# An encoder layer in f32 on eight cores: gate biases as rows, TensorE warmed, residuals on TensorE, last chunks in pieces, one table transfer, and the mixing of x in three products of rounded parts

## The diff under test

- The gate biases come as rows, spread over the partitions by three products of TensorE at the start. A gate block then gets its bias and its tanh where it lies, with no fold. The three branches are merged as rows too; only the merged rows are folded, two folds where there were six. Of 28 such folds 18 stay.
- Three products on zeroed data run on TensorE ahead of everything.
- `pT` and the rows of x are each split into a part rounded to the F32R type and a rest; `mix_x` adds three products of F32R parts in place of one f32 product.
- ALPHA times the residual is added by a product with a scaled identity into the bank of the output projection, or of the MLP; the layer norm reads that bank. The first norm's input is doubled, with 4 EPS.
- The last two chunks are loaded in four pieces each.
- xo, the table and lambda come in one transfer. The transposes of x1 are two steps. There are 13 early slots, and six more open later.

```diff
-SLOTS = 14
+SLOTS = 13
...
-OPENED_BY = [("scores", HEADS - 1)] * 4 + [("mix_x", 7)]
+OPENED_BY = [("scores", HEADS - 1)] * 4 + [("mix_x", 7)] * 2
...
-                if c == LAST:
-                    for k in range(2):
-                        sp.dma_start(tile(raw[SLOT[c]], k, D), tile(stream[c], k, D)).then_inc(end_ready[k], 16)
+                if chunk in ENDING:
+                    for k in range(KH):
+                        sp.dma_start(tile(raw[SLOT[c]], k), tile(stream[c], k)).then_inc(end_ready[ENDING.index(chunk)][k], 16)
                     continue
                 sp.dma_start(raw[SLOT[c]][:], stream[c]).then_inc(raw_ready[SLOT[c]], 16)
                 if c == FIRST:
+                    sp.dma_start(consts_sb[:], consts).then_inc(table_loaded, 16)
+                if c == FIRST + 1:
                     sp.dma_start(onehot_sb[:], bias_table).then_inc(onehot_loaded, 16)
-                    sp.dma_start(lam_sb[:], lam_p.to_broadcast([P, 4 * DK])).then_inc(lam_loaded, 16)
-                    sp.dma_start(table_sb[:], table).then_inc(table_loaded, 16)
-                if c == FIRST + 1:
-                    sp.dma_start(xo[:], xo_in).then_inc(xo_loaded, 16)
...
# ScalarE
+                elif kind == "stage" and s[1][:2] == "gl":
+                    n = int(s[1][2])
+                    wait_acc_read(act, s[1])
+                    act.activation(gate[:, n, :], gate[:, n, :], ACT.Tanh, scale=0.5).then_inc(gate_ready, 1)
...
+                    wait_turned(act, s)
+                    act.activation(pT_hi[:, :, i * T:(i + 1) * T], pT[:, :, i * T:(i + 1) * T], ACT.Copy).then_inc(p_hi_ready, 1)
+                elif kind == "x_turn":
+                    f = s[1]
+                    wait_turn(act, s)
+                    if f >= 2:
+                        act.wait_ge(part_done, mix_no["mix_x", f - 2] + 1)
+                    act.activation(x_rows_hi[f % 2][:].rearrange("p k d -> p (k d)"), bank(s)[:], ACT.Copy).then_inc(x_hi_ready, 1)
...
# VectorE
+                elif kind == "stage" and s[1][:2] == "gl":
+                    n = int(s[1][2])
+                    wait_chunk(dve, s[1], 1)
+                    dve.wait_ge(gate_rows_set, 3)
+                    dve.tensor_tensor(gate[:, n, :], acc_of(s[1])[:, 0:HB], gate[:, n, :], ALU.add).then_inc(acc_read(s[1]), 1)
...
-                    dve.tensor_copy(x_rows_sb[f % 2][:].rearrange("p k d -> p (k d)"), bank(s)[:]).then_inc(bank_free(s), 1)
+                    dve.wait_ge(x_hi_ready, f + 1)
+                    dve.tensor_tensor(x_rows_lo[f % 2][:].rearrange("p k d -> p (k d)"), bank(s)[:],
+                                      x_rows_hi[f % 2][:].rearrange("p k d -> p (k d)").bitcast(F32),
+                                      ALU.subtract).then_inc(bank_free(s), 1)
...
+                elif kind == "p_low":
+                    i = s[1]
+                    dve.wait_ge(p_hi_ready, i + 1)
+                    cols = slice(i * T, (i + 1) * T)
+                    dve.tensor_tensor(pT_lo[:, :, cols], pT[:, :, cols], pT_hi[:, :, cols].bitcast(F32),
+                                      ALU.subtract).then_inc(p_lo_ready, 1)
...
-                    dve.scalar_tensor_tensor(rows[:], rows[:], ALPHA, part[0][:], ALU.mult, ALU.add).then_inc(part_free[0], 1)
-                    dve.wait_ge(part_free[0], part_use(("lnrow", 0), 0) + 2)
-                    norm(1)
+                elif kind == "norm":
+                    wait_chunk(dve, *(("down7", 1) if s[1] else ("wo1", 1)))
+                    norm(s[1])
...
# TensorE
+            pe.wait_ge(idle_set, 1)
+            for _ in range(3):
+                pe.matmul(turn[1][:, 0:HB], es[3][:, 0:P], es[3][:, 0:HB], start=True, stop=True)
+
+            pe.wait_ge(gate_rows_loaded, 48)
+            for j in range(3):
+                g = gate_rows[32 * j:32 * j + 2, :]
+                mm = pe.matmul((acc + turn)[j][:], g[:, NB:NB + P], g[:, 0:NB], start=True, stop=True)
+            mm.then_inc(gate_rows_spread, 1)
...
                     for k in range(S // P):
-                        mm = pe.matmul(part[f % 4][:], x_rows_sb[f % 2][:, k, :], pT[:, k, :], start=k == 0, stop=k == S // P - 1)
+                        for lhs, rhs in ((hi, pT_hi), (hi, pT_lo), (low, pT_hi)):
+                            mm = pe.matmul(part[f % 4][:], lhs[:, k, :], rhs[:, k, :], start=k == 0 and lhs is hi and rhs is pT_hi,
+                                           stop=k == S // P - 1 and lhs is low)
...
+                elif kind == "residual":
+                    k = s[1]
+                    pe.wait_ge(alpha_set, k + 1)
+                    wait_part_read(pe, ("lnrow", k))
+                    if k:
+                        pe.wait_ge(x_ready, 4)
+                    else:
+                        pe.wait_ge(rows_loaded, 16)
+                    pe.matmul(part[k][:], alpha[:], rows[:], start=True, stop=False)
```

More of the change, by code:

```diff
@@ L61 @@
 chunk cb0 1; stage cb0; scores 0; scores 1; exp 0; exp 1
[L62 to L66, removed]
+chunk gl0 0; fold cb0; scale 0; scale 1
+chunk gl0 1; stage gl0; turn_p 0; p_low 0; turn_p 1; p_low 1
+chunk gl1 0; scores 2; scores 3; exp 2; exp 3
+chunk gl1 1; stage gl1; scale 2; scale 3
+chunk dk1 0; turn_p 2; p_low 2; turn_p 3; p_low 3; band 1; near cc1 0; near cc1 1
 chunk dk1 1; kT 4; kT 5; kT 6; kT 7; near ch1 0; near ch1 1
@@ L76 @@
 chunk gl2 0; fold cb1; scale 4; scale 5
[L77 to L84, removed]
+chunk gl2 1; stage gl2; turn_p 4; p_low 4; turn_p 5; p_low 5
+chunk mq0 0; scores 6; scores 7; exp 6; exp 7
+chunk mq0 1; stage mq0; scale 6; scale 7; x_turn 0
+chunk mq1 0; turn_p 6; p_low 6; turn_p 7; p_low 7; fold mq0
+chunk mq1 1; stage mq1; x_turn 1; mix_x 0
+chunk gl3 0; fold mq1; x_turn 2; mix_x 1
+chunk gl3 1; stage gl3; x_turn 3; mix_x 2; x_turn 4; mix_x 3
+chunk mk0 0; x_turn 5; mix_x 4
 chunk mk1 0; z_stage 0 0; x_turn 6; mix_x 5
@@ L89 @@
 chunk gl4 1; stage gl4; z_fold 1 1
-chunk gl5 0; fold gl4
+chunk gl5 0
 chunk gl5 1; stage gl5; m_scores 0
-chunk out0_0 0; fold gl5; m_scores 1
+chunk out0_0 0; m_scores 1
 chunk out0_0 1; stage out0_0; m_turn 0
-chunk out0_1 0; fold out0_0; m_turn 1; mem_turn 0
+chunk out0_1 0; m_turn 1; mem_turn 0
 chunk out0_1 1; stage out0_1
-chunk dv0 0; fold out0_1; mem_turn 1; mix_mem 0
+chunk dv0 0; mem_turn 1; mix_mem 0
 chunk dv1 0; mem_turn 2; mix_mem 1
@@ L105 @@
 chunk out1_0 1; stage out1_0
-chunk out1_1 0; fold out1_0
+chunk out1_1 0; pairs
 chunk out1_1 1; stage out1_1
-chunk out2_0 0; fold out1_1
+chunk out2_0 0; residual 0
 chunk out2_0 1; stage out2_0
 chunk out2_1 0; fold out2_0
-chunk out2_1 1; stage out2_1; ax; pairs
+chunk out2_1 1; stage out2_1
 chunk wo0 0; fold out2_1
@@ L118 @@
 chunk up1 0; fold up0
-chunk up1 1; stage up1
+chunk up1 1; stage up1; residual 1
 chunk down0 0; fold up1
@@ L146 @@
 chunk down7 0
[L147 removed]
+chunk down7 1; norm 1; lnstat 1
 """
@@ L165 @@
 assert sorted(W_CHUNKS) == sorted(s for s in CHUNKS if s[0] not in SPECIAL)
-ACC_BLOCKS = [s[0] for s in W_CHUNKS if s[1] == 0 and s[0][:2] not in ("dk", "mk") and s[0][:4] != "down" and s[0] != "wo1"]
+ACC_BLOCKS = [s[0] for s in W_CHUNKS if s[1] == 0 and s[0][:2] not in ("dk", "mk") and s[0][:4] != "down" and s[0][:2] != "wo"]
 ACC_NO = {b: i for i, b in enumerate(ACC_BLOCKS)}
 NEAR = [s[1:] for s in SCHEDULE if s[0] == "near"]
-STAGES = [s for s in SCHEDULE if s[0] == "z_stage" or s[0] == "stage" and ("fold", s[1]) in SCHEDULE]
+STAGES = [s for s in SCHEDULE if s[0] == "z_stage" or s[0] == "stage" and s[1][:3] != "out" and ("fold", s[1]) in SCHEDULE]
 STAGE_NO = {s: i for i, s in enumerate(STAGES)}
@@ L239, in at @@
             return nc.alloc_sbuf_tensor_at(name, shape, dt, offset=origin + int(kb * KB))
-        A = 8 * (SLOTS - 3)
-        slot_at = [8 * s for s in range(SLOTS - 3)] + [A + 72, A, A + 8]
+        A = 8 * (SLOTS - 2)
+        slot_at = [8 * s for s in range(SLOTS - 2)] + [A, A + 8]
         ym = at("ym", A, [P, KT, MEM_HEADS, T], F32)
@@ L302, in build @@
         raw = [at(f"raw{i}", kb, [P, CHUNK], F32) for i, kb in enumerate(slot_at)]
[L304 to L309, removed]
+        xo = consts_sb[:, 0:KT * TH].rearrange("p (k t) -> p k t", t=TH)
+        table_sb = consts_sb[:, KT * TH:KT * TH + 282]
+        lam_sb = consts_sb[:, KT * TH + 282:KT * TH + 282 + 4 * DK]
+        taps = table_sb[:, 0:24].rearrange("p (w c) -> p w c", w=3)
+        subln = table_sb[:, 24:25]
+        ident = table_sb[:, 25:153]
+        sides = table_sb[:, 153:281]
+        side_sign = table_sb[:, 281:282]
         signs = small[:, 53:55]
-        eps_col = small[:, 1:2]
+        eps_cols = small[:, 0:2]
+        eps_col = eps_cols[:, 1:2]
         lam_e = small[:, 2:4]
@@ L341, in build @@
         tile_ready = [[sem(f"tile_ready{c}_{k}") for k in range(KH)] for c in range(FIRST)]
-        end_ready = [sem(f"end_ready{k}") for k in range(2)]
+        end_ready = [[sem(f"end_ready{c}_{k}") for k in range(KH)] for c in range(2)]
```

(79 more changed lines are left out.)

124 lines of the change are left out of this document (66 added, 58 removed).

## The computation

```python
proj = x @ w_in                      # 10 groups of 1024 columns
c_h, c_b, c_c, dq, dk, dv, mq, gl = split(proj)
out_a = (c_b * depthwise_conv3(c_c * c_h)) @ w_conv_out
att = sum_k (softmax(q1 k1 + bias) - lam * softmax(q2 k2 + bias)) v     # 8 heads
out_b = (rms_norm(att) * subln_g * 0.2) @ w_diff_out
out_c = softmax(mq mk) mv @ w_mem_out                                    # 4 heads, mk, mv from mem
ga, gb, gc = split(sigmoid(gl + b_gate))
x = layer_norm(ALPHA * x + (ga * out_a + gb * out_b + gc * out_c) @ w_o)
x = layer_norm(ALPHA * x + square(relu(x @ w_mlp1)) @ w_mlp2)
```

## Where the time went without the edit

| what | value |
|---|---|
| time, median of 3 runs | 344.0 us (343.65 to 344.75) |
| time of the profiled execution | 343.49 us |
| span of its slowest core (core 7) | 341.7 us |
| spans of the 8 cores | 331.4 to 341.7 us |
| granted TensorE clock, cores 2 and 3; the six others | 0.98 to 0.99; 0.95 |
| granted clock of core 7 at 0 to 255, 255 to 300, 300 to 330 us | 1.00, 0.79, 0.81 |
| DMA share of core 7 at 20 to 190, 190 to 220, 255 to 300 us | 0.99 to 1.00, 0.96, 0.99 |
| moved by one core | 106.37 MB, mean 311 GB/s |

### Its profile

One profiled execution on the slowest core, in us unless ns is written; L12 is line 12 of the kernel. 1 busy time (PEld: TensorE's weight loads), 2 busy tenths in 40 slices (PEclk: granted clock), 3 DMA queues, 4 the chain that ended last, 5 costly groups with the idle time before them and its releaser, 6 DMA issues.

```text
span 341.7 us, 4535 instructions; the slowest of 8 cores (331.4 to 341.7 us)
## 1 busy us (share of the span) xinstructions
PE 317.4 (93%) x1880; PEld 167.2 (49%) x1880; DVE 102.3 (30%) x213; ACT 47.8 (14%) x112; POOL 5.0 (1%) x15
## 2 busy tenths in 40 slices
PE   0999989999998999999999999989995999999992
PEld 0434454554455555545545768845623544444430
DVE  0009795721968652111202122210213000000004
ACT  1000101510010332112121122213011000000000
POOL 0000100000000000000001000000000000000000
PEclk9999999999999999999999999999996888888886
DMA  7999999999999999999999999999999999999900
GB/s 134 296 345 280 309 287 364 329 339 350 342 347 323 339 347 340 333 333 334 347 340 340 327 320 302 328 323 332 343 337 345 345 337 350 343 332 307 332 17 31
DMA packets 16579, 106.37 MB, mean 311 GB/s; under 512 B 1984, under 2 KB 2496, under 8 KB 4272
## 3 DMA queue, kind: packets, MB, share of 16 engines
q1 hardware_dynamic: 16032, 104.74, 92.2%
q0 software_dynamic: 528, 1.35, 1.4%
HBM read 105.80 MB, written 0.28 MB: 310 GB/s over the span
## 4 chain that ended last, share of the span: by engine, by line
PE 84%; DVE 11%; DMA 2%; issue 2%; ACT 0%; DVEq 0%; SPq 0%
PE acc L840 32%; PE part L860 17%; PE part L840 12%; PE part L1039 8%; DVE near_ch L758 5%; PE turn L968 3%; PE part L1074 2%; PE turn L1055 2%; DMA raw<-stream 2%; PE turn L1019 1%; PE turn L1005 1%; DVE band L679 1%; PE turn L974 1%; PE turn L1029 1%; PE turn L1012 1%
## 5 line engine op out<-in xcount | busy, mean ns | idle before, releaser
L860 PE MATMUL part<-raw,raw 128*128 128x512 f32 x128 | 58.2, 614 | 8.2 <-DMA raw<-stream 8.2
L840 PE MATMUL acc<-raw,xo 128*64 128x256 f32 x512 | 60.1, 383 | 0.0
L840 PEld LDWEIGHTS acc<-raw,xo 128*64 128x64 f32 x512 | 34.8, 137 | 26.2 <-issue 10.8
L860 PEld LDWEIGHTS part<-raw,raw 128*128 128x128 f32 x128 | 24.9, 198 | 38.5 <-issue 38.4
L840 PE MATMUL acc<-raw,x 128*64 128x256 f32 x256 | 36.1, 446 | 0.7 <-issue 0.7
L840 PE MATMUL part<-raw,h 128*64 128x512 f32 x128 | 36.5, 704 | 0.0
L840 PEld LDWEIGHTS acc<-raw,x 128*64 128x64 f32 x256 | 21.6, 161 | 16.8 <-issue 7.1
L1039 PE MATMUL part<-pT,x_rows_sb 128*128 128x512 f32 x64 | 28.8, 592 | 0.0
L709 DVE TENSOR_SCALAR stage<-acc 128x256 f32<-128x256 f32 x8 | 3.4, 424 | 62.6 <-PE acc L840 62.6
L758 DVE SCALAR_TENSOR_TENSOR near_ch<-raw,xo,near_ch 128x512 f32<-128x512 f32 x28 | 18.7, 747 | 0.0
L758 DVE SCALAR_TENSOR_TENSOR near_cc<-raw,xo,near_cc 128x512 f32<-128x512 f32 x28 | 18.7, 741 | 0.0
(11 more groups left out here) (132 smaller groups left out, 248.9 us busy)
## 6 DMA issues: line engine op xcount, KB each, us to landing
raw<-stream SPq DMA_DIRECT2D x96, 1024.0 KB, 20.0
raw<-stream SPq DMA_DIRECT2D x8, 256.0 KB, 7.7
band<-bias_rows POOLq DMA_DIRECT2D x2, 512.0 KB, 14.3
raw<-stream SPq DMA_DIRECT2D x2, 512.0 KB, 28.8
xo<-xo SPq DMA_DIRECT2D x1, 264.0 KB, 14.9
rows<-x_rows POOLq DMA_DIRECT2D x1, 256.0 KB, 8.3
out<-rows SPq DMA_DIRECT2D x2, 128.0 KB, 1.8
table_sb<-table SPq DMA_DIRECT2D x1, 185.0 KB, 11.8
```

The source lines that it names most:

```text
L840: mm = pe.matmul(dst[a * T:(a + 1) * T], stationary[a], moving[a], start=start, stop=stop)
L860: mm = pe.matmul(part[f][:], w[:, cols], tile(raw[SLOT[CHUNK_NO["xT", half]]], k), start=half == 0 and k == 0, stop=half == 1 and k == KH - 1)
```

## Measured

The kernel now needs 3.2% less time.

| | before | after |
|---|---|---|
| time, median of 4 runs | 344.38 us (343.65 to 345.39) | 333.76 us (332.66, 333.18, 334.34; one of 366.99) |
| ratio after to before | | 0.9675, 95% interval 0.9618 to 0.9731 |
| span of the slowest core, profiled | 341.7 us | 331.4 us |
| last load lands, that core | about 325.5 us | about 321.5 us |
| last product ends, that core | 334.8 us | 325.2 us |

The ratio, and the ranges of runs further down, leave out runs like that of 366.99 us, in which the granted clock of two cores fell to 0.83. In many runs of either kernel some pairs of cores have a mean granted TensorE clock near 0.945 and the others one near 0.985. The kernel before needs about 341 us on the first sort and 334 on the second, the kernel after 331 and 329 to 330.5, so how much a run gains depends on the clock its cores were given. This matters for all that follows.

What follows compares the result with a forecast made beforehand. The prediction took loads and TensorE as nearly balanced, with TensorE ending about 9.2 us later. From 344.0 us it took 8.4 at the end and 0.7 off the closing chain, giving 334.9, stated as 335.0 us, range 331.5 to 342.

Steps and rivals of the forecast that it cites:

- What TensorE is spared shortens the run until it has caught up; beyond that the loads decide.: Whole run: TensorE ends about 9.2 us behind the loads; time spared on it shortens the run up to that lag.
- The mixing, 28.8 us to 21, 8 us less.: Mixing of x on TensorE: 96 rounded products at about 0.22 us replace 64 instructions at 0.45 us, 8 us less.
- Ten folds fewer, 4.5 us.: Folds on TensorE: ten of 28 go, at 0.45 us a fold, 4.5 us less.
- More than the lag, so the end moves onto the loads.: End of the run: TensorE's net saving of about 10.5 us exceeds its 9.2 us lag, so the loads decide.
- The pieces of the last chunks, as a term of the end.: End of the run: smaller pieces leave about 0.8 us of products after the last landing instead of 9.2.
- The residual, 0.69 us.: Closing chain: removing the residual addition ahead of the statistics takes 0.69 us off; two residual products add 2 x 0.9 us.
- The warming and the gate rows in the idle start.: Start of the run: both fall into TensorE's 8.2 us of idle start.

## Afterwards

### Why the prediction was right, and where it was not

**The main cause.** TensorE was the flow that ended last on the cores that set the time, about 9.2 us behind the loads, and the change takes 9.3 us out of its order between 57 and 248 us (first scores to output projection: 191.1 us before, 181.8 after). On cores with a mean granted clock near 0.945 that took the span from about 341 to 331 us. With the mixing of x alone put back to f32 those cores took 335.2 us, and TensorE needed 5.0 of the 9.3 us again: the three products of rounded parts are the largest single piece, over half of TensorE's gain and 4.3 of the 10 us of span.

**"What TensorE is spared shortens the run until it has caught up; beyond that the loads decide."** Right. With two of the three products left out TensorE was another 14.3 us earlier, and the cores still ended at 331.1 us (lower clock) and 330.7 us (higher). The loads are a floor there: TensorE then waits 10 us for them, and the last one lands at 322 us as after the change.

**The mixing, 28.8 us to 21, 8 us less.** The mechanism was right and the size was not: TensorE's order gives back 5.0 to 5.4 us. The prediction took an f32 instruction at its busy time, 0.45 us, and half of it, 0.22, for a rounded product. The timeline shows what a step takes of the order. Here are the start and duration of a step's instructions and of what follows, first in the kernel before, core 7 (8 instructions for 4 products), then in the one after, core 6 (the first three of 12, and what follows):

```profile
138.44 3.60 PE L1039 MATMUL part<-pT,x_rows_sb 128*128 128x512 f32 x8
141.97 1.95 PE L840 MATMUL acc<-raw,xo 128*64 128x256 f32 x16
```

```profile
137.15 0.48 PE L1098 MATMUL part<-pT_hi,x_rows_hi 128*128 128x512 f32 x1
137.47 0.40 PE L1098 MATMUL part<-pT_lo,x_rows_hi 128*128 128x512 f32 x1
137.70 0.40 PE L1098 MATMUL part<-pT_hi,x_rows_lo 128*128 128x512 f32 x1
...
140.09 1.95 PE L878 MATMUL acc<-raw,consts_sb 128*64 128x256 f32 x16
```

A step goes from 3.53 us to 2.94, so the eight go from 28.2 to 23.5 and not to 21. That is 4.7 us less, and 0.7 more comes from the transposes ahead of a step, behind which it starts 0.1 us sooner. From the first mixing product to what follows the last one it is 43.5 us with the mixing in f32 and 38.1 after the change, 5.4 less; at the landmark 5.0 are left, as the kernel after has 0.4 us more of waits for other things on the way.

A rounded product costs 0.23 us from start to start within the step and 0.245 with the step's two ends, where an f32 instruction, of which each f32 product has two, costs 0.44. Three rounded products take 0.83 of the time of one f32 product. The Trainium skill (FP8 and Floating Point Precision, TensorE Precision Notes) has a true f32 product as four passes through the array, high and low parts each with each. Three products in which one pass of the four is dropped would take three quarters of the time, which is an estimate from that page; the measured 0.83 lies somewhat above it.

**Ten folds fewer, 4.5 us.** Right in kind, and a little too large: about 3.9 us, an estimate from the timeline. The rows of the kernel before, core 7, show a chunk product, the fold behind it (two transposes) and what follows, twice:

```profile
226.82 1.95 PE L840 MATMUL acc<-raw,ym 128*64 128x256 f32 x16
228.70 0.44 PE L968 MATMUL turn<-table_sb,stage 128*128 128x128 f32 x2
229.07 1.95 PE L840 MATMUL acc<-raw,ym 128*64 128x256 f32 x16
...
190.95 1.95 PE L840 MATMUL acc<-raw,u 128*64 128x256 f32 x16
192.82 0.44 PE L968 MATMUL turn<-table_sb,stage 128*128 128x128 f32 x2
193.10 3.62 PE L1055 MATMUL turn<-raw,z 128*128 128x256 f32 x16
```

Where the folds are gone, three chunk products stand in a row, in the kernel after:

```profile
224.45 5.40 PE L878 MATMUL acc<-raw,att 128*64 128x256 f32 x48
229.68 1.90 PE L878 MATMUL acc<-raw,o 128*64 128x256 f32 x16
```

There a chunk product takes 5.23 / 3 = 1.74 us of the order, with a fold alone behind it 2.25, so such a fold costs 0.51. Where products of another small step follow the fold at once, it costs 0.28 (192.82 to 193.10). Of the ten removed folds five are of the first kind and five of the second. With ten other folds' transposes done a second time TensorE was only 1.4 us later and the cores took 332.2 us (lower clock): that prices transposes in a row and not the break that a fold makes.

The 9.3 us then come out nearly whole: 5.4 from the mixing and 3.9 from the folds, less 1.1 for the first residual product, and 0.8 of shorter waits (TensorE waits 1.2 us less for the probabilities, as the score products stand further back in its order, and 0.4 more elsewhere). That is 9.0; 0.3 us stay open. The moved steps were not tried apart.

**"More than the lag, so the end moves onto the loads."** This is the step that failed on the slowest core. Its last load landed 3 to 4 us sooner as well, at about 321.5 instead of 325.5 us, and TensorE ended 3.6 us behind it. That slots come free sooner when TensorE is ahead is the likely reason, but it was not tried apart. On cores with the higher clock the step held: core 0 waited 7 us for loads. That the predicted 335.0 us comes within 1.3 us of 333.8 is partly luck: the last product was put at 326.3 us, 0.8 us behind loads that were assumed not to move, and it came at 325.2 us, where TensorE's own order put it (334.8 less 9.3, less 0.3 for the smaller last products).

**The pieces of the last chunks, as a term of the end.** Only 0.8 us of products were to follow the last landing thanks to them. With the last two chunks loaded as before and all else changed, cores took 331.8 us (lower clock) and 330.8 us (higher), at most 0.9 and 1.7 us more than with the pieces.

**The residual, 0.69 us.** The closing chain is shorter by that. But with both residual additions put back on VectorE the median was 334.5 us against 334.1, since the product that replaces one costs TensorE as much. At the first norm the same shows in the timeline. TensorE's gap behind the output projection is shorter: the up products start 5.4 us behind its last start instead of 6.8, since the addition is gone and the transposes of x1 are in two steps. The up products take about 10 us in both kernels (9.9 and 10.1). But then the second residual product stands ahead of the first down product and takes 1.3 us (kernel after, core 6):

```profile
260.77 1.34 PE L1158 MATMUL part<-rows,alpha 128*128 128x512 f32 x2
```

So from the output projection to the first down product it is 23.7 us in both. In the gap the granted clock falls to 0.50 (the 1.2 GHz level) and stays there for 6 to 7 us in both kernels, until some way into the up products. Stretches of the kernel before, core 7, and then of the one after, core 6: length, busy time of TensorE, its weight loads, VectorE, ScalarE and GpSimd, granted clock, DMA share, GB/s.

```profile
260.00:262.00 2.00, 1.27 (x6) 0.85 (x8) 0.17 (x1) 0.60 (x1) 0.00 (x0) 0.50 0.98 360
264.00:266.00 2.00, 2.00 (x14) 1.28 (x12) 0.00 (x0) 0.00 (x0) 0.00 (x0) 0.56 0.98 365
```

```profile
250.00:252.00 2.00, 1.91 (x9) 1.07 (x10) 0.56 (x2) 0.38 (x1) 0.00 (x0) 0.50 1.02 365
254.00:256.00 2.00, 2.00 (x16) 1.28 (x14) 0.00 (x0) 0.00 (x0) 0.00 (x0) 0.70 0.98 324
```

**The warming and the gate rows in the idle start.** They cost nothing that shows (the first scores start at 56.5 us, before at 56.9), and they bring nothing that shows. The timeline's row of the first 32 key instructions, of the kernel before and then of the one after:

```profile
8.25 16.41 PE L860 MATMUL part<-raw,raw 128*128 128x512 f32 x32 [8.25 <-DMA raw<-stream]
```

```profile
7.70 16.55 PE L898 MATMUL part<-raw,raw 128*128 128x512 f32 x32
```

They take as long as before, 16.4 and 16.6 us, and other cores scatter by as much as the start differs. A run without the warming was not made, and neither was one with the fourteenth early slot or the separate small transfers back.

**What the prediction did not see** is how much hangs on the clock. On a chip where nearly all cores of the kernel before had the higher clock the same change gave a ratio of 0.9877, not 0.9675: its cores went from 334.4 to 330.5 us only, as TensorE was already close behind the loads there. In the profiled run of the kernel before, the two cores with clocks of 0.987 and 0.984 had to wait for the last loads already, 1.9 and 2.6 us.

### What to carry to other kernels

Where two flows are level, find the later one at the very end (last landing against last product) and on the cores with the lowest granted clock: time spared on it counts up to the gap, and the other flow may move as well. Measure spared time on TensorE between landmarks in its order, not by busy time, which rose for the very group that became faster. In f32 a product split into rounded part and rest, as three rounded products, took 0.83 of the time on TensorE here, with ScalarE and VectorE having room for the copies (16% and 32% busy). Price a small step by what it adds from start to start in the timeline, as its busy time is mostly latency.

### What the runs showed of the hardware

- The lower clock comes by pairs of cores (0 and 1, 2 and 3, and so on), not by die: in the profiled run of the kernel after cores 2 and 3 have 0.945 and 0.948, cores 0 and 1 of the same die 0.987 and 0.983, and likewise 6 and 7 beside 4 and 5. In all 84 runs on the three chips that list their clocks, no core was low without the other of its pair. On the lower pairs the granted clock goes 1.00, then 0.50 behind the first norm's gap, then 1.00 for 3 to 4 us, then 0.81 to the end; on the others it stays at 1.00 after the gap. That this pattern is the same in both kernels is seen; what makes a pair fall was not tried.
- Transposes 128 x 128 done again in a row cost about 0.1 us each on the path (1.4 us for 16), while the page puts some 0.3 us against each one's instructions.
- Mixing in f32 put back cost TensorE 5.0 us at the output projection and 3.2 us at the first down product (263.3 - 54.6 against 262.0 - 56.5 us). The difference lies in the stretch at half clock behind the norm, which lasted about 3 us on that core (0.56 and 0.58 from 252 to 256 us) and some 6 us on the core of the kernel after. On core 0 of the same run it lasted from about 253 to 260 us. Why its length differs stays open.
